# Attention with unnormalised probabilities: sums of two heads spread by TensorE, evictions in another order, rows issued by ScalarE

## The chip, the cores and the metric

The program runs on the 8 cores of one Trainium2 chip. Each core computes 128 of the 1024 positions and loads what it needs for itself; there is no exchange between cores. The metric is the device time of the slowest core, in microseconds, as a median of several runs.

## The reference, cut to what matters

Two layers over x (1024 x 1024), float32. The change lies in layer 0's attention:

```
def _forgetting_attention(h, w_in, b_f, w_o):
    proj = h @ w_in                                   # q, k, v of 16 heads of 64, and 16 gates
    logf = jax.nn.log_sigmoid(proj[..., 3 * D_ATT:] + b_f)
    F = jnp.cumsum(logf, axis=1)
    ...
        s = jnp.einsum('bqhd,bkhd->bhqk', qi, k) * scale
        s = s + Fi[..., None] - F_k[:, :, None, :]
        s = jnp.where(kpos[None, :] <= qpos[:, None], s, NEG)
        p = jax.nn.softmax(s, axis=-1)
        return jnp.einsum('bhqk,bkhd->bqhd', p, v)
    ...
    return o @ w_o
```

Around it: a modulated norm ahead, whose shifts, scales and gates come from `c_act @ ada_w` (112 rows of 128 x 1024 in all, called rows below), the gated residual, a gated ConvFFN, then layer 1 with a window of 128 keys, its ConvFFN, and a final norm.

## The kernel before

A core holds the normed input H (1024 features by 1024 positions) and computes q for its own 258 positions (the layer after it looks back), k and v for all 1024. float32 is carried as a high and a low part (`fp32r`), so a product is three matmuls. The code is written engine by engine; each engine runs its list in order, and semaphores join them.

The attention is 48 units: head h = n // 3, third r = n % 3 of the 258 queries (86 rows). For unit n:
- TensorE: `scores(n)` (4 matmuls of up to 512 keys and one that adds the causal mask) into one of two pairs of banks;
- VectorE: `maxima(n)` (L1369) adds the head's bias row and takes the maximum, and negates it;
- ScalarE: `exponentials(n)` (L1042) writes Pr and the sums dn;
- VectorE: `reciprocal(n)`; then `normalise(n)` multiplies Pr (86 x 1024) by it, on ScalarE (L1052), in the tail on VectorE (L1382);
- TensorE: `turn(n)` (L726), 8 transposes of 86 x 128; ScalarE `turned_high` (L1059) and VectorE `turned_low` (L1389) bring them to PT;
- TensorE, once for each head: `values(h)`; ScalarE `low_values` (L1068) copies a half to tmpO, VectorE `add_values` (L1395) adds both into O. The second half of the next `turn` writes the bank that `add_values` reads, and waits for it (o_add).

`fillers(n)` puts the q, k and v projections ("ops") of the later heads between these, in three parts a, b, c: TensorE's unit is turn(n), a, scores(n+2), b, values (where n % 3 is 2), c. Two banks alternate between ops; op o starts when op o-2 is evicted, by ScalarE `project_high` and VectorE `project_low`. The fillers reach to unit 38; the units from 39 on are the tail, where `keep_busy` puts four products of no use ahead of each turn. The first matmul tiles of the output projection (`out_steps`, m = 0 and 1, k = 0 to 6) stand in units 46 and 47, the rest behind.

VectorE also forms a dot product for each row (`dot_rows`, L1284): 63 of them in units 0 to 38, from three places (`ada_raw`). SP issues the rows' loads (`load_row`, L496) in one list with the weight tiles (`load`, L520): a tile's load waits until GpSimd has split the tile that had its place, and the rows behind it in the list wait too. ScalarE issues the bias rows (L1035: one row of 4 KB to 86 partitions); that of head h+2 goes out behind the last exponential of head h.

Behind the output projection GpSimd splits the weights of the first ConvFFN (L602).

Of the kernel before, what the change touches and what calls it, by code (L numbers as in the profile page):

```python
# [120 lines left out]
EARLY_OPS, EARLY_UNITS, FILL_UNITS, DOT_UNITS = 19, 5, 39, 39  # L121
# [16 lines left out]
def op_bank(o):  # L138
    return [6, 7, 2, 3, 4, 5, 0, 1, 6, 7, 2, 3, 4][o] if o < START_OPS - 1 else 6 + o % 2

# [54 lines left out]
def normalise_on_dve(n):  # L195

    return in_tail(n)


def normalised(n, dve):  # L200
    return sum(normalise_on_dve(i) == dve for i in range(n))


# [4 lines left out]

def outputs_at(n):

    i = n - (UNITS - UNITS_G)
    if 0 <= i < UNITS_G // 2:
        return [i]
    return [KT - 2] if i == UNITS_G // 2 + 1 else []
# [68 lines left out]
def program(nc, x_t, c_row, ada_t, mod_b, gains, w_z, w_stream, b_f, sinks, conv, ident, causal, pad, valid,  # L283
            alibi, out_t):
    ctx = ExitStack()
    with ctx:
# [18 lines left out]
        bias = [at(f"bias{i}", [P, T], F32, kb) for i, kb in enumerate((193, 180.75))]  # L305
# [69 lines left out]
        dn = at("dn", [P, 2], F32, CB + 7.46875)  # L375
        rd = at("rd", [P, 2], F32, CB + 7.5)
# [6 lines left out]
        tmpO = at("tmpO", [P, W], F32, CB + 7.75)  # L383

# [36 lines left out]
        bias_in = [sem(f"bias_in{i}") for i in range(2)]  # L421
        s_ps, s_max, nm_done, p_exp, rd_done = (sem(s) for s in ("s_ps", "s_max", "nm_done", "p_exp", "rd_done"))
        p_readyA, p_readyD = sem("p_readyA"), sem("p_readyD")
# [78 lines left out]
        def _(sp):  # L502
# [51 lines left out]
            j = ADA0 + 3  # L554
# [11 lines left out]
            for t in range(T_OUT_A, TILES):  # L566
# [52 lines left out]
        def _(pe):  # L619
# [32 lines left out]

            def project(o, k):

                kind, pg, part, t = op_kind(o)
                if k == 0:
# [51 lines left out]
            def turn(n):  # L708

                dve = normalise_on_dve(n)  # L710
# [121 lines left out]
            for n in range(UNITS):  # L832
# [7 lines left out]
                for s in a:  # L840
                    project(*s)
                if not in_tail(n):
# [5 lines left out]
                if tail and n + 1 < UNITS:  # L848
                    turn(n + 1)
                if n >= UNITS - 2:  # L850

                    pe.wait_ge(p_exp, UNITS - 1)
                    out_steps(0, n - (UNITS - 2), range(KT - 1))
# [5 lines left out]
            keep_busy(6, 0, 7)  # L859
# [97 lines left out]
        def _(act):  # L957
# [76 lines left out]
            def load_bias(h):  # L1034
                act.dma_start(bias[h % 2][0:QR], dF[h:h + 1, :].partition_broadcast(QR)[:, 0, :]).then_inc(bias_in[h % 2], 16)  # L1035

            def exponentials(n):
                act.wait_ge(nm_done, n + 1)
                if n >= 2:
                    act.wait_ge(tp_ps, n - 1)  # L1040
                keys = keys_of(n)
                A(Pr[0:QR, n % 2, 0:keys], banks2(2 * (n % 2))[0:QR, 0:keys], ACT.Exp,  # L1042
                  bias=nm[0:QR, n % 2:n % 2 + 1], accum_out=dn[0:QR, n % 2:n % 2 + 1]).then_inc(p_exp, 1)
                h, r = divmod(n, QT)
                if r == QT - 1 and h + 2 < NH:
                    load_bias(h + 2)

            def normalise(n):
                i = n % 2
                act.wait_ge(rd_done, n + 1)  # L1050
                keys = keys_of(n)
                A(Pr[0:QR, i, 0:keys], Pr[0:QR, i, 0:keys], ACT.Identity, scale=rd[0:QR, i:i + 1]).then_inc(p_readyA, 1)  # L1052
# [16 lines left out]

            def out_high(hp):  # L1070
                act.wait_ge(o_add, 2 * hp + 2)
                A(Os[:, hp, 0, :], O[:, hp, :], ACT.Copy).then_inc(os_hi, 1)

            for o in range(2, START_OPS):
                if o == START_OPS - 1:
# [5 lines left out]
                    normalise(0)  # L1081
# [657 lines left out]
```

## Time and profile before

| | us |
|---|---|
| median of 3 runs | 832.29 (832.1 to 832.92) |
| the profiled execution | 832.95 |
| its span, slowest core (core 2) | 831.2 |
| spans of the 8 cores | 821.5 to 831.2 |

The span runs from the first to the last instruction of the slowest core; 1.75 us of the profiled execution lie around it. Busy shares are averages over stages with different limits. The clock columns give the share of TensorE's full clock that was granted; it has two levels, 1.2 and 2.4 GHz.

### The profile page before, as it was taken

To read this page: it belongs to the slowest core of one execution; us is meant where nothing else is said; L and a number is where in the kernel's file an instruction comes from. 1 tells how busy PE (TensorE), PEld (TensorE's weight loads), DVE (VectorE), ACT (ScalarE), POOL (GpSimd) and SP (SyncE) were. 2 spreads that over 40 slices of the span, in tenths; PEclk is the share of its full clock that TensorE was granted. 3 is DMA by queue.
4 is the path that set the end of the run, shared out by engine and by line. 5 is a ranking of instruction groups with operands and counts; after the bars stand their busy time and mean duration, and the time that the engine had idled before them with its cause. 6 is when DMAs were issued, how large, how long until landed. Compare 5 with 4: busy or idle time off the path is not lost.

```text
span 831.2 us, 15294 instructions; the slowest of 8 cores (821.5 to 831.2 us)
## 1 busy us (share of the span) xinstructions
PE 774.9 (93%) x5871; PEld 719.7 (87%) x5871; DVE 564.7 (68%) x1160; ACT 409.1 (49%) x786; POOL 344.5 (41%) x443
## 2 busy tenths in 40 slices
PE   7599998999899899997899999999999999999996
PEld 5368787897788779976899999999999999999996
DVE  1797587788888788887546987777675284566401
ACT  4535364455555555564355766665444762333300
POOL 0003454047305522208793999999996000000000
PEclk9989999999999989999899999999999999999998
DMA  8961345556555664518540866766988995699900
GB/s 242 340 212 52 124 142 184 180 181 206 172 177 162 193 191 150 170 48 294 199 177 13 298 227 204 247 229 209 302 303 257 322 334 188 190 334 325 347 11 26
DMA packets 48760, 169.61 MB, mean 204 GB/s; under 512 B 5680, under 2 KB 8112, under 8 KB 48560
## 3 DMA queue, kind: packets, MB, share of 16 engines
q1 hardware_dynamic: 46760, 161.63, 59.5%
q10 hardware_dynamic: 1928, 7.00, 2.7%
q8 instruction: 47, 0.77, 0.4%
q14 instruction: 25, 0.20, 0.1%
HBM read 168.03 MB, written 0.59 MB: 203 GB/s over the span
## 4 chain that ended last, share of the span: by engine, by line
PE 50%; POOL 18%; DVE 12%; DMA 9%; issue 7%; ACT 4%; SPq 1%; DVEq 0%; ACTq 0%; POOLq 0%
PE banks L626 46%; POOL splB L602 15%; DMA ada_first<-in_ada_t 3%; DVE ada_first L1284 2%; DMA bias<-scratch_f 2%; DMA ada_raw<-in_ada_t 2%; DVE banks L1369 2%; PE banks L726 2%; POOL splA L602 2%; DMA rawA<-in_w_stream 1%; DVE ada_raw L1284 1%; ACT K L1025 1%; POOL splA L598 1%; DVE X L1309 1%; PE banks L641 1%
## 5 line engine op out<-in xcount | busy, mean ns | idle before, releaser
L602 POOL TENSOR_TENSOR splB<-rawB,splB 128x256 fp32r<-128x256 f32 x248 | 226.0, 949 | 20.5 <-ACT splB L968 19.9
L1284 DVE CUSTOM_DVE_ANT_0 ada_raw<-ada_raw,cb,modb 128x1024 f32<-128x1024 f32 x96 | 133.4, 1394 | 8.3 <-DMA ada_raw<-in_ada_t 8.0
L598 POOL TENSOR_SCALAR splA<-rawA 128x256 fp32r<-128x256 f32 x80 | 38.5, 507 | 223.8 <-PE banks L626 192.6
L626 PE MATMUL banks<-H,splA 128*128 128x512 f32 (+1 forms) x576 | 128.1, 368 | 0.4 <-POOL splA L602 0.4
L626 PE MATMUL banks<-H,splB 128*128 128x258 f32 x1056 | 126.8, 282 | 1.4 <-DVE cG L1538 0.7
L626 PEld LDWEIGHTS banks<-H,splB 128*128 128x128 f32 x1056 | 126.2, 189 | 1.8 <-issue 0.9
L626 PEld LDWEIGHTS banks<-H,splA 128*128 128x128 f32 x576 | 95.6, 194 | 16.2 <-issue 1.0
L1042 ACT ACTIVATE Pr<-banks,nm 86x1024 f32<-86x1024 f32 (+1 forms) x48 | 51.8, 1080 | 93.8 <-DVE nm L1371 93.8
L626 PE MATMUL banks<-splA,H 128*128 128x256 f32 x672 | 92.9, 290 | 5.1 <-DVE splA L1279 4.7
L626 PEld LDWEIGHTS banks<-splA,H 128*128 128x128 f32 x672 | 85.6, 194 | 7.7 <-DVE splA L1279 5.4
L968 ACT ACTIVATE splB<-rawB 128x1024 fp32r<-128x1024 f32 x71 | 74.5, 1052 | 22.9 <-DMA rawB<-in_w_stream 21.5
L626 PE MATMUL banks<-H2B,rawC 128*128 128x130 f32 x704 | 79.3, 275 | 1.1 <-DVE cG L1538 0.7
L626 PEld LDWEIGHTS banks<-H2B,rawC 128*128 128x128 f32 x704 | 78.9, 190 | 1.5 <-issue 0.9
L1369 DVE CUSTOM_DVE_ANT_0 banks<-banks,bias 86x1024 f32<-86x1024 f32 (+1 forms) x48 | 56.7, 1182 | 15.1 <-PE banks L704 11.5
L626 PE MATMUL banks<-hid,splB 128*128 128x256 f32 x528 | 64.2, 283 | 1.4 <-POOL splB L602 1.4
L626 PEld LDWEIGHTS banks<-hid,splB 128*128 128x128 f32 x528 | 63.6, 192 | 1.9 <-POOL splB L602 1.8
L602 POOL TENSOR_TENSOR splA<-rawA,splA 128x256 fp32r<-128x256 f32 x80 | 64.3, 834 | 1.7
L1454 DVE SCALAR_TENSOR_TENSOR X<-banks,mods,X 128x258 f32<-128x258 f32 (+3 forms) x32 | 13.3, 418 | 74.4 <-PE banks L626 74.3
L726 PE MATMUL banks<-id_f,Pr 86*128 86x86 f32 x369 | 38.2, 244 | 20.5 <-DVE O L1395 12.6
L726 PEld LDWEIGHTS banks<-id_f,Pr 86*128 86x128 f32 x369 | 34.0, 144 | 24.8 <-DVE O L1395 13.6
L626 PE MATMUL banks<-K,Q 128*86 128x512 f32 x192 | 53.7, 404 | 0.3 <-DVE K L1351 0.3
L1059 ACT ACTIVATE PT<-banks 128x688 fp32r<-128x688 f32 x48 | 35.8, 746 | 31.0 <-PE banks L726 30.2
(144 smaller groups left out, 1199.5 us busy)
## 6 DMA issues: line engine op xcount, KB each, us to landing
ada_raw<-in_ada_t SPq DMA_DIRECT2D x96, 512.0 KB, 6.6
rawC<-in_w_stream SPq DMA_DIRECT2D x82, 512.0 KB, 12.8
rawB<-in_w_stream SPq DMA_DIRECT2D x78, 512.0 KB, 5.6
rawA<-in_w_stream SPq DMA_DIRECT2D x22, 512.0 KB, 6.6
ada_first<-in_ada_t SPq DMA_DIRECT2D x8, 1024.0 KB, 16.8
bias<-scratch_f ACTq DMA_DIRECT2D x15, 344.0 KB
X<-in_x_t SPq DMA_DIRECT2D x4, 1024.0 KB, 15.3
X<-in_x_t SPq DMA_DIRECT2D x1, 1032.0 KB, 10.3
```

What stands on the lines that cost most here:

```text
L598: last = pool.tensor_scalar(to[:, 0, q], raw[:, q], 1.0, 1.0, ALU.mult, ALU.mult)
L602: last = pool.tensor_tensor(to[:, 1, q], raw[:, q], to[:, 0, q].bitcast(F32), ALU.subtract)
L626: last = pe.matmul(dst, stat, mov, start=start, stop=stop)
L641: pe.matmul(bank(b, lo, lo + P), mean_w[:], mean_w[:], start=True, stop=True)
L726: last = pe.transpose(bank(b + kt // 4, kt % 4 * QR, kt % 4 * QR + QR), Pr[0:QR, n % 2, kt * P:kt * P + P], id_f[0:QR, 0:QR])
L968: A(split_slot(t)[:, 0], raw, ACT.Copy).then_inc(w_hiA, 1)
L1025: last = A(K[0:64, slot, e, part * HALF:part * HALF + HALF], PS[64 * e:64 * e + 64, b, :], ACT.Copy)
L1042: A(Pr[0:QR, n % 2, 0:keys], banks2(2 * (n % 2))[0:QR, 0:keys], ACT.Exp, bias=nm[0:QR, n % 2:n % 2 + 1], accum_out=dn[0:QR, n % 2:n % 2 + ...
L1059: A(PT[:, 0, :, r * QR:r * QR + QR].rearrange("p (b i) q -> p b i q", b=2), PS[:, turn_bank(n):turn_bank(n) + 2, 0:4 * QR].rearrange("p b ...
L1284: V_.tensor_tensor_reduce(raw, raw, cb[:], 1.0, modb[:, b:b + 1], ALU.mult, ALU.add, mods[:, b:b + 1]).then_inc(ada_step, 1)
L1369: V_.tensor_tensor_reduce(s, s, bias[h % 2][0:QR, 0:keys], 1.0, NEG, ALU.add, ALU.max, mx[0:QR, i:i + 1]).then_inc(s_max, 1)
L1454: V_.scalar_tensor_tensor(XS[stage][:, m, :], bank(first + m % banks, 0, N_IN[stage]), mods[:, gate + m:gate + m + 1], src[:, m], ALU.mult ...
```

## The change

It has six parts.

1. Pr is turned as the exponential leaves it; `normalise` and its semaphores go. dn and rd hold 6 sums at a time, of two heads (a pair p). Once for each pair VectorE takes 6 reciprocals, ScalarE's `spread(p)` writes them over 64 columns (6 ACTIVATEs of 86 x 64 into rd_wide), TensorE's `reciprocals_across(p)` turns those by 3 matmuls into a filler bank, and VectorE's `divide(p)` multiplies O by them. Their places are units 7, 13, 18, 24, 30 and 36 for the first six pairs, behind part a, in the bank that the next op will use; the last two pairs stand at the end.
2. In a unit, ScalarE and VectorE take the evictions of part c behind the next unit's turned tile, and those of part b behind `low_values` and `add_values`.
3. ScalarE issues 60 of the rows: one behind each exponential, and one behind the next turned tile where a unit has two dots.
4. The bias of head 15 goes to a place of its own (that of `ada_raw` 0), at unit 38.
5. The fillers end at unit 37 in place of 38; `keep_busy` in the tail is 1 in place of 4.
6. Units 46 and 47 take k = 0 to 5 of the output projection; k = 6 stands behind `values(15)`.

```
-EARLY_OPS, EARLY_UNITS, FILL_UNITS, DOT_UNITS = 19, 5, 39, 39
+EARLY_OPS, EARLY_UNITS, FILL_UNITS, DOT_UNITS = 19, 5, 38, 39
+LAST_BIAS_UNIT = 38
...
+def bias_slot(h):
+    return 2 if h == NH - 1 else h % 2
...
+def recip_place(p):
+    return next((n, fillers(n)[0][-1][0]) for n in range(UNITS_P * (p + 1), UNITS)
+                if fillers(n)[0] and 2 <= fillers(n)[0][-1][1] < KT - 1)
...
             for n in range(UNITS):
-                for _ in range(min(sum(dots(n)), ADA_FFN - j)):
-                    load_row(sp, j)
-                    j += 1
...
                 for j in rows_after(t):
+                    if j == ADA_FFN:
+                        sp.wait_ge(s_max, UNITS)
...
+            def reciprocals_across(p):
+                pe.wait_ge(rd_spread, p + 1)
+                b = recip_bank(p)
+                for r in range(QT):
+                    last = pe.matmul(bank(b, r * QR, r * QR + QR), rd_wide[r][0:QR], id_f[0:QR, 0:QR], start=True, stop=True)
+                last.then_inc(recip_ps, 1)
...
+                if k == 0 and o - 1 in RECIP_OPS:
+                    pe.wait_ge(o_div, RECIP_OPS.index(o - 1) + 1)
...
                 if in_tail(n) and n + 2 < UNITS:
-                    keep_busy(b, 0, 4)
-                pe.wait_ge(p_readyD if dve else p_readyA, normalised(n, dve) + 1)
+                    keep_busy(b, 0, 1)
+                pe.wait_ge(p_exp, n + 1)
...
+                if n in RECIP_UNITS:
+                    p = RECIP_UNITS.index(n)
+                    pe.wait_ge(pj_lo, RECIP_OPS[p])
+                    reciprocals_across(p)
...
+            def spread(p):
+                act.wait_ge(rd_done, p + 1)
+                if p:
+                    act.wait_ge(recip_ps, p)
+                for e in range(2):
+                    for r in range(QT):
+                        last = A(rd_wide[r][0:QR, HD * e:HD * e + HD], mean_w[0:QR, 0:HD], ACT.Identity,
+                                 scale=rd[0:QR, p % 2, QT * e + r:QT * e + r + 1])
+                last.then_inc(rd_spread, 1)
...
+            c = []
             for n in range(UNITS):
+                turned_high(n)
+                if n:
+                    next_rows(dots(n - 1)[1])
+                if n % UNITS_P == UNITS_P - 2 and n < UNITS - 2:
+                    spread(n // UNITS_P)
+                for o in ended(c):
+                    project_high(o)
                 a, b, c = fillers(n)
-                turned_high(n)
                 for o in ended(a):
                     project_high(o)
-                if n + 1 < UNITS and not normalise_on_dve(n + 1):
-                    normalise(n + 1)
                 if n + 2 < UNITS:
                     exponentials(n + 2)
-                for o in ended(b):
-                    project_high(o)
+                next_rows(dots(n)[0])
+                if n == LAST_BIAS_UNIT:
+                    act.wait_ge(ada_step, ADA_FFN - 1)
+                    load_bias(NH - 1)
...
                 if n % QT == QT - 1:
                     low_values(n // QT)
-                for o in ended(c):
+                for o in ended(b):
                     project_high(o)
...
+            def divide(p):
+                dve.wait_ge(o_add, 2 * p + 2)
+                dve.wait_ge(recip_ps, p + 1)
+                b = op_bank(RECIP_OPS[p] + 1) if p < KT - 2 else 3 - (p - KT + 2)
+                V_.scalar_tensor_tensor(O[:, p, :], bank(b, 0, W), float(D), O[:, p, :], ALU.mult, ALU.mult).then_inc(o_div, 1)
```

VectorE's list from the maxima of one unit to the turned tile of the next, in unit 14, before (ISA on `bias` is `maxima`, on `ada_raw` a dot, `O` is `add_values`, `PT` is `turned_low`):

```order
L1369 ISA banks,mx<-banks,bias_60 86x1024
L1369 ISA mx 86x1
L1371 TENSOR_SCALAR nm<-mx 86x1
L1284 ISA ada_raw_64,mods<-ada_raw_64,cb,modb 128x1024
L1284 ISA mods 128x1
L1376 RECIPROCAL rd<-dn 86x1
L1346 SCALAR_TENSOR_TENSOR Q<-banks,Q 64x258 x4
L1395 TENSOR_TENSOR O<-banks,tmpO 64x258
L1284 ISA ada_raw_65,mods<-ada_raw_65,cb,modb 128x1024
L1284 ISA mods 128x1
L1389 TENSOR_TENSOR PT<-banks,PT 128x8x86
```

and of the change, in the same unit:

```order
L1424 ISA banks,mx<-banks,bias_60 86x1024
L1424 ISA mx 86x1
L1426 TENSOR_SCALAR nm<-mx 86x1
L1337 ISA ada_raw_67,mods<-ada_raw_67,cb,modb 128x1024
L1337 ISA mods 128x1
L1453 TENSOR_TENSOR O<-banks,tmpO 64x258
L1399 SCALAR_TENSOR_TENSOR Q<-banks,Q 64x258 x4
L1337 ISA ada_raw_68,mods<-ada_raw_68,cb,modb 128x1024
L1337 ISA mods 128x1
L1447 TENSOR_TENSOR PT<-banks,PT 128x8x86
```

The reciprocal has gone, and the add stands ahead of the four evictions of q.

ScalarE's list in units 14 to 16 of the change (`PT` is `turned_high`, `Pr` the exponential, `tmpO` `low_values`, `rd_wide` the spread):

```order
L1065 DMA bias_60<-scratch_f 86x1024
L505 DMA ada_raw_66<-in_ada_t 128x1024
L1054 ACTIVATE K<-banks 64x512 x2
L1085 ACTIVATE PT<-banks 128x8x86
L505 DMA ada_raw_67<-in_ada_t 128x1024
L1102 ACTIVATE rd_wide_143<-mean_w,rd 86x64
L1102 ACTIVATE rd_wide_144<-mean_w,rd 86x64
L1102 ACTIVATE rd_wide_145<-mean_w,rd 86x64
L1102 ACTIVATE rd_wide_143<-mean_w,rd 86x64
L1102 ACTIVATE rd_wide_144<-mean_w,rd 86x64
L1102 ACTIVATE rd_wide_145<-mean_w,rd 86x64
L1074 ACTIVATE Pr,dn<-banks,nm 86x896
```

A row stands right behind a bias row in the one list, and the spread stands between a turned tile and the next exponential.

TensorE's list in unit 18 of the change, from turn(18) to the turn behind it:

```order
L745 MATMUL banks<-id_f,Pr 128x86 x7
L633 MATMUL banks<-splA,H 128x256 x12
L668 MATMUL banks<-id_f,rd_wide_143 128x86
L668 MATMUL banks<-id_f,rd_wide_144 128x86
L668 MATMUL banks<-id_f,rd_wide_145 128x86
L633 MATMUL banks<-K,Q 86x512 x4
L724 MATMUL banks<-causal_r,id_r 86x86
L633 MATMUL banks<-splA,H 128x256 x24
L745 MATMUL banks<-id_f,Pr 128x86 x8
```

Before, the scores followed the 12 matmuls of part a directly; three products of the spread sums now stand between, and they wait for the eviction of the op that ended in unit 17.

## Rows read from the trace of the kernel before

**Rows 1.** Core 2: stretch, length, busy of PE, PEld, DVE, ACT, POOL; PEclk, DMA share, GB/s.

```profile
92.00:160.00 68.00, 62.74 (x399) 53.51 (x398) 48.68 (x99) 37.34 (x64) 28.98 (x48) 0.97 0.52 168
230.00:300.00 70.00, 65.04 (x454) 58.54 (x455) 55.00 (x113) 38.15 (x70) 25.53 (x40) 0.95 0.58 181
372.00:410.00 38.00, 30.33 (x212) 26.87 (x212) 28.70 (x54) 16.71 (x31) 33.29 (x55) 0.87 0.76 258
450.00:600.00 150.00, 148.03 (x1236) 147.43 (x1235) 118.18 (x183) 95.00 (x148) 147.32 (x158) 1.00 0.72 234
```

**Rows 2.** Waits of TensorE, 95 to 360 us: total, times, longest.

```profile
PE banks L726 <- DVE O L1395: 12.0, 5, 3.5
PE banks L726 <- ACT Pr L1052: 1.3, 1, 1.3
```

**Rows 3.** Timeline of TensorE: start, length, line, operation, idle before and releaser.

```profile
141.54 1.61 PE L626 MATMUL banks<-splA,H 128*128 128x256 f32 x12
146.99 0.44 PE L726 MATMUL banks<-id_f,Pr 86*128 86x86 f32 x3 [3.54 <-DVE O L1395]
147.22 2.72 PE L626 MATMUL banks<-splA,H 128*128 128x256 f32 x12
```

**Rows 4.** Timeline of VectorE ahead of two of the five waits of rows 2.

```profile
144.73 1.28 DVE L1284 CUSTOM_DVE_ANT_0 ada_raw<-ada_raw,cb,modb 128x1024 f32<-128x1024 f32 x1 [3.97 <-DMA ada_raw<-in_ada_t]
207.78 1.74 DVE L1346 SCALAR_TENSOR_TENSOR Q<-banks,Q 64x258 fp32r<-64x258 f32 x4 [1.29 <-ACT Q L1020]
```

**Rows 5.** Timeline of SP's queue ahead of the first.

```profile
125.73 12.64 SPq L520 DMA_DIRECT2D rawA<-in_w_stream  x3
138.42 1.38 SPq L496 DMA_DIRECT2D ada_raw<-in_ada_t  x3
```

**Rows 6.** Groups of ScalarE and VectorE, 95 to 372 us: busy, mean ns; idle before.

```profile
L1052 ACT ACTIVATE Pr<-Pr,rd 86x1024 f32<-86x1024 f32 (+1 forms) x39 | 43.3, 1110 | 1.5 <-DVE rd L1376 1.4
L1059 ACT ACTIVATE PT<-banks 128x688 fp32r<-128x688 f32 x39 | 29.1, 746 | 25.7 <-PE banks L726 25.0
L1030 ACT ACTIVATE V<-banks 128x128 fp32r<-128x128 f32 x48 | 10.4, 269 | 3.5 <-PE banks L626 3.4
L1284 DVE CUSTOM_DVE_ANT_0 ada_raw<-ada_raw,cb,modb 128x1024 f32<-128x1024 f32 x63 | 82.1, 1304 | 8.3 <-DMA ada_raw<-in_ada_t 8.0
L1389 DVE TENSOR_TENSOR PT<-banks,PT 128x688 fp32r<-128x688 f32 x39 | 34.1, 874 | 8.0 <-ACT PT L1059 7.3
L1356 DVE TENSOR_TENSOR V<-banks,V 128x128 fp32r<-128x128 f32 x48 | 11.7, 285 | 4.3 <-ACT V L1030 4.3
```

**Rows 7.** Timelines in the tail: SP's queue, TensorE, ScalarE.

```profile
371.26 4.31 SPq L520 DMA_DIRECT2D rawB<-in_w_stream  x8
374.64 1.10 PE L641 MATMUL banks<-mean_w 128*128 128x128 f32 x8
380.72 1.14 PE L626 MATMUL banks<-K,Q 128*86 128x512 f32 x4
388.07 0.38 ACT L1068 ACTIVATE tmpO<-banks 64x258 f32<-64x258 f32 x1 [3.83 <-PE banks L626]
396.80 1.41 PE L726 MATMUL banks<-id_f,Pr 86*128 86x86 f32 x8 [3.55 <-DVE Pr L1382]
408.92 0.76 PE L726 MATMUL banks<-id_f,Pr 86*128 86x86 f32 x8
412.06 2.07 PE L626 MATMUL banks<-PT,V 128*128 128x258 f32 x16
415.96 18.13 PE L626 MATMUL banks<-Os,splB 128*128 128x258 f32 x150 [0.28 <-DVE Os L1400]
```

**Rows 8.** The chain: the load of the last head's bias.

```profile
375.65 18.55 DMA bias<-scratch_f
```

**Rows 9.** A bias load alone on the DMA engines (columns as in rows 1).

```profile
134.00:139.00 5.00, 4.55 (x35) 3.88 (x34) 3.99 (x9) 3.84 (x6) 4.92 (x8) 1.00 0.13 52
```

**Rows 10.** The page, DMA issues: count, KB each, median us to landing.

```profile
ada_raw<-in_ada_t SPq DMA_DIRECT2D x96, 512.0 KB, 6.6
```

More of the change, by code:

```diff
@@ L192, in in_tail @@
     return n >= TAIL
[L195 to L201, printed above, removed]
 def turn_bank(n):
     return 6 if in_tail(n) and (n - TAIL) % 2 else 4
+UNITS_P = 2 * QT
+def recip_place(p):
+    return next((n, fillers(n)[0][-1][0]) for n in range(UNITS_P * (p + 1), UNITS)
+                if fillers(n)[0] and 2 <= fillers(n)[0][-1][1] < KT - 1)
+RECIP_UNITS, RECIP_OPS = zip(*(recip_place(p) for p in range(KT - 2)))
 def outputs_at(n):
     i = n - (UNITS - UNITS_G)
-    if 0 <= i < UNITS_G // 2:
+    if 0 <= i < KT - 2:
         return [i]
-    return [KT - 2] if i == UNITS_G // 2 + 1 else []
+    return []
 def dots(n):
@@ L304, in program @@
         PT = at("PT", [P, 2, KT, W], F32R, 164.5)
-        bias = [at(f"bias{i}", [P, T], F32, kb) for i, kb in enumerate((193, 180.75))]
+        bias = [at(f"bias{i}", [P, T], F32, kb) for i, kb in enumerate((193, 180.75, 201.25))]
+        dn = at("dn", [P, 2, UNITS_P], F32, 180.625)
+        rd = at("rd", [P, 2, UNITS_P], F32, 180.6875)
         O = at("O", [P, KT, W], F32, 184.75)
@@ L849, in _ @@
                     turn(n + 1)
+                if n == UNITS - 1:
+                    pe.wait_ge(p_exp, UNITS)
+                    reciprocals_across(KT - 2)
                 if n >= UNITS - 2:
                     pe.wait_ge(p_exp, UNITS - 1)
-                    out_steps(0, n - (UNITS - 2), range(KT - 1))
+                    out_steps(0, n - (UNITS - 2), range(KT - 2))
                 if n % QT == QT - 1:
@@ L857, in _ @@
                     project(*s)
-            keep_busy(6, 0, 7)
+            reciprocals_across(KT - 1)
+            for m in range(2):
+                out_steps(0, m, (KT - 2,))
+            keep_busy(6, 0, 5)
             for m in range(KT):
@@ L1417, in _ @@
                     maxima(1)
-                    reciprocal(0)
-            reciprocal(1)
+            c = []
             for n in range(UNITS):
-                a, b, c = fillers(n)
                 if in_tail(n) and n + 2 < UNITS:
                     maxima(n + 2)
-                if in_tail(n - 1) and n + 1 < UNITS:
-                    reciprocal(n + 1)
-                if n + 1 < UNITS and normalise_on_dve(n + 1):
-                    normalise(n + 1)
                 if n % QT == 0 and in_tail(n - 1):
@@ L1430, in _ @@
                 turned_low(n)
+                for o in ended(c):
+                    project_low(o)
+                a, b, c = fillers(n)
                 for o in ended(a):
                     project_low(o)
+                if n in RECIP_UNITS:
+                    divide(RECIP_UNITS.index(n))
                 if not in_tail(n):
@@ L1435, in _ @@
                 dot_rows(min(1, dots(n)[0]))
-                if not in_tail(n):
-                    reciprocal(n + 2)
-                for o in ended(b):
-                    project_low(o)
-                dot_rows(dots(n)[0] - min(1, dots(n)[0]))
+                if n % UNITS_P == UNITS_P // 2 and n < UNITS - UNITS_P:
+                    reciprocal(n // UNITS_P)
                 if n % QT == QT - 1 and not in_tail(n):
                     add_values(n // QT)
-                for o in ended(c):
+                for o in ended(b):
                     project_low(o)
@@ L1447, in _ @@
                     out_low(hp)
+            reciprocal(KT - 1)
+            divide(KT - 2)
+            out_low(KT - 2)
             add_values(NH - 1)
+            divide(KT - 1)
             out_low(KT - 1)
```

56 lines of the change are left out of this document (29 added, 27 removed).

## The prediction

> **What bounds the kernel now.** I read the stages first. In the filler units, 92 to 372 us, TensorE is busy for 93% of the time, and the stretches 92 to 160 and 230 to 300 were granted 0.97 and 0.95 of the full clock [rows 1]. In the tail, 372 to 410, it is busy for 30.3 of 38 us at 0.87. The waits then say what it lacks: 12.0 us of the filler units go to five waits of a turn for `add_values`, and 1.3 to the first turn, which waits for ScalarE's normalise [rows 2]. The timeline of VectorE tells two causes apart. Ahead of the wait of 3.54 us it stood 3.97 us for a row of `ada_raw` [rows 3, 4]: SP's queue had spent 12.64 us on three weight tiles, and the row's load was issued behind them, at 138.42 [rows 5]. Ahead of another, the add stood behind four evictions of q: 1.29 us until ScalarE had done its half, and 1.74 [rows 4]. The long waits also cost clock: the same 12 matmuls took 1.61 us before the wait and 2.72 behind it [rows 3], the lower of the two levels. In the tail one wait of 3.55 us stands out [rows 7], for the last head's bias, which took 18.55 us to come [rows 8]. Behind the attention GpSimd's splits set the pace, busy 147 of 150 us [rows 1]. They start when the output projection gives the places back, so what the attention saves moves everything behind it.
>
> **The filler units, part by part.** The part that goes: of the 12.0 us I take 11.0. The add now stands ahead of the evictions of part b and no reciprocal stands ahead of it, and rows are no longer behind tiles; one short wait of the five has neither cause. The first turn's 1.3 goes with the normalise. With the waits the clock comes back: 0.03 x 68 + 0.05 x 70 = 5.5 us. Sum 17.8.
>
> ScalarE gives up 39 x 1.11 = 43 us [rows 6] and VectorE a reciprocal for each unit. Neither is the bound, and I give nothing for it here. ScalarE's spread, 48 ACTIVATEs of at most 0.27 us each (the 128x128 copy [rows 6]), costs 1.6 us at most in one unit of six. It lies in the time in which ScalarE waits for the maxima. The 60 issues of rows lie behind a running exponential or a turned tile; if they did not, they would cost 60 x 0.46 (three rows in 1.38 us on SP [rows 5]), 28 us of an engine that frees 43.
>
> What is added on TensorE's path: six times three products of the spread sums. Eight turns of 86 x 86 take 0.76 us, so three take 0.3 [rows 7]; four plain float32 products took 1.10, so three take 0.8. The operands are plain float32 as in the latter, only narrower: 0.7, and 6 x 0.7 = 4.2 us (1.8 to 5.0).
>
> Ahead of three of the six (units 7, 18 and 30) TensorE waits for the eviction of the op that ended in the part c before. That eviction now stands behind the turned tile: 0.75 on ScalarE, 0.87 on VectorE, then two pieces of 0.285, 2.2 us behind the turn [rows 6]. TensorE covers 1.6 of it with its 12 matmuls of part a [rows 3]. So it waits 0.6 us where VectorE is on time, and 1.9 where a row's dot (1.3 us [rows 6]) stands ahead. I take 1.3, near the middle, for a dot ends each of these units' predecessors: 3.9 us (1.8 to 5.7). Queued behind on TensorE are the scores, and VectorE's `divide` and maxima wait with them. The other places (13, 24, 36) fall within an op whose predecessor was evicted a part earlier: nothing. For evictions that come later in other units I take 0.7, since two banks leave the next op as cover, 24 matmuls or 3.2 us [rows 3]; nothing to 2.
>
> Filler units: 17.8 - 4.2 - 3.9 - 0.7 = 9.0 us gained.
>
> **The tail.** SP issues the first output tile when the fillers have ended, at 371.26; the last turn starts at 408.92 [rows 7]: 37.7 us for nine units. In them lie the wait of 3.55 for the bias and 0.13 x 38 = 4.9 of clock [rows 1]. Without these a unit takes (37.7 - 3.55 - 4.9) / 9 = 3.25 us. The change has ten units in its tail, 32.5 us. VectorE loses a reciprocal and a normalise from each; I take nothing for that, since at the end of each head ScalarE stands for `values` (3.83 us [rows 7]) before it may evict the next turned tile, and that lap keeps its length (bound above: 0.9 x 10 = 9 us gained).
>
> The clock: with one useless product in place of four, TensorE does less in its waits; I take 3 us lost, against 4.9 before (0 to 10). The bias: it is issued behind the exponential of unit 40, which stands behind the eviction of the last filler, some 4 us behind the end of the fillers, as before (375.65 against 371.26). The same flood of eight tiles is in the queues. With 18.55 us it lands at 22.5; the maxima of unit 45 want it some 6.6 units in, at 21.5. So its own place moves the load one unit ahead but does not hide it: 1 us remains. Tail: 32.5 + 3 + 1 = 36.5, 1.2 us gained. Unit 38's scores, turn and values (1.14 + 0.76 + 2.07 [rows 7]) were ahead of 371.26 and are now counted in the ten units: 4.0 us more.
>
> The end: two sets of products of sums, 1.4, and a `divide` between the add and the last `Os`, 0.4 (between the pieces of 0.285 and 1.3 [rows 6]); the six matmuls of k = 6 that now fill this wait give back 6/150 x 18.13 = 0.7. Cost 1.1.
>
> **Sum.** 9.0 + 1.2 + 4.0 - 1.1 = 13.1 us. The span of 831.2 becomes 818.1; with 1.75 around it 819.85; the execution was 0.66 above the median of the runs: 819.2. I forecast 819.
>
> **Rules of the Trainium skill on moved loads.** The row of the queue shows a load that was late because it was issued late [rows 5], and that is gone when another engine issues it. The Trainium skill, DMA: Bandwidth & Descriptors, section Issuing engines are not separate DMA queues, says that loads of all issuers share the same 16 DMA engines, and that a second issuer saves the time of issuing and nothing else. The trace agrees as to the sharing: in the flood of SP's tiles ScalarE's bias was slow [rows 8]. By it alone the rows would arrive no earlier, and the sum would be the second rival's.
>
> **Rivals.**
> First, slower: a row is held up behind a bias row in ScalarE's one list. A bias load keeps only 0.13 of the DMA engines, 2 of 16, busy at 52 GB/s [rows 9], so its 344 KB take 6.6 us alone and up to 18.55 in a flood [rows 8]. A row's landing takes 6.6 [rows 10]. VectorE comes back to a place after three rows, 63 rows in 39 units of 7.1 us (92 to 372): 13.2 us. The two together need 13.2: no slack. For it: the order puts a row right behind each bias. Against it: the bias has two engines to itself while no tile is loaded, and the 6.6 of a row holds its own share of flood. Each miss costs what the wait at 147 did, 3.54 and half of 5.5: 6.3 us. From three such misses in the twelve loads on the gain is gone; with five it is 819 + 31 = 850. The Trainium skill, same page, section Queues, rings and completion order, says that each issuer has one ring on each DMA engine, in whose order descriptors start, and that the engine takes the rings in turn. The trace agrees as to the turns, by the same load. Two loads on ScalarE's ring no row here shows. By that rule a row waits for the whole of a bias on two engines, where before it took turns with it.
> Second, no change: rows arrive no earlier from another queue. Then VectorE's 8.0 us for rows [rows 6] stay, with two waits like that of rows 3 (7.1 us) and the 5.5 of clock: 819 + 12.6 = 831.6.
> Third, TensorE falls to the lower level for most of the tail. A unit holds 1.14 + 0.3 + 0.76 + 0.7 = 2.9 us of work at the full clock, and 2.9 x 2.72 / 1.61 = 4.9 at the lower one, 1.65 over its 3.25. Five units cost 8, of which 3 are counted: 824. Before, a turn took 1.41 in place of 0.76 in just such a stretch [rows 7].
> Fourth, better: VectorE's freed 9 us in the tail count, and the sums wait only 1.8 + 1.8: 819 - 9 - 4.5 = 805.5.
>
> **How the numbers follow.** The forecast has 0.62; with the bounds above its own range is 811 to 827. The slow rival has 0.11, no change 0.04, the low clock 0.13, the better case 0.10. From 805 to 829 about 0.18 is left out: the slow rival, no change, and a little of the better one. A difference of 0.2%, 1.7 us, is about what can be told from no change. Faster: 0.62 + 0.13 + 0.10 = 0.85; same 0.04; slower 0.11.
>
> **What would show it.** Right: the waits of a turn for the add fall from 12.0 us to under 3; VectorE's wait for rows falls from 8.0 us to under 2; the stretches 92 to 160 and 230 to 300 show a clock of 0.99 or more; TensorE waits 0.6 to 1.9 us ahead of the products of sums in three units; the last head's bias still ends a wait, of about 1 us; the fillers end near 358. Wrong: VectorE waiting for rows behind each bias; a clock under 0.85 over the tail; GpSimd's first split of the ConvFFN starting no earlier.

## The result: 1.0% slower, and the profile after

| | us |
|---|---|
| median of the change, 4 runs | 840.58 (840.06 to 841.08) |
| median of before in the same rounds | 832.19 |
| ratio | 1.0096, 95% interval 1.0079 to 1.0113 |
| profiled execution, span of its slowest core (core 5) | 840.06, 838.3 |
| spans of the 8 cores | 830.0 to 838.3 |

The forecast was 819 (805 to 829). The three marks that the prediction used tell where the miss lies. SP issues the first output tile, which is the end of the fillers, at 382.70 where 358 was forecast and 371.26 stood before [rows 7]. From there to the last turn it takes 32.8 us where 36.5 was forecast. What follows is as long as before but for 0.6 us. So the tail came out better than forecast, and the whole miss lies in the filler units, which end 24.7 us later than forecast.

Stages of core 5 after (columns as in [rows 1]):

```profile
92.00:160.00 68.00, 63.05 (x395) 53.03 (x394) 47.76 (x91) 29.05 (x59) 29.89 (x48) 0.97 0.60 168
230.00:300.00 70.00, 64.41 (x468) 58.21 (x468) 53.41 (x103) 28.16 (x63) 25.50 (x40) 0.99 0.57 172
300.00:350.00 50.00, 45.79 (x309) 40.66 (x308) 35.32 (x70) 20.60 (x47) 9.31 (x13) 0.93 0.48 138
384.00:416.00 32.00, 24.97 (x187) 21.83 (x186) 23.98 (x46) 20.10 (x40) 26.26 (x48) 0.95 0.77 266
450.00:600.00 150.00, 148.21 (x1237) 147.62 (x1236) 115.92 (x188) 92.83 (x149) 140.06 (x153) 1.00 0.67 221
```

ScalarE, which gave up the normalise, is busy for 29 us of the first stretch in place of 37 [rows 1], and TensorE no more than before. The clock that should have come back is at 0.97, 0.99 and 0.93. The waits of TensorE, 92 to 372 us (total, times, longest):

```profile
PE banks L745 <- DVE O L1453: 11.2, 8, 2.8
PE banks L633 <- DVE K L1404: 2.5, 2, 1.8
PE banks L633 <- DVE V L1409: 1.9, 4, 0.8
PE banks L633 <- DVE PT L1447: 1.7, 1, 1.7
PE banks L745 <- DVE PT L1447: 1.6, 1, 1.6
PE banks L668 <- DVE V L1409: 1.5, 2, 0.8
```

The turns still wait 11.2 us for the add (12.0 before [rows 2]), now in eight places in place of five, and evictions have been added: 20.4 us in all. The waits of ScalarE in the same stretch show a releaser that the list of before did not have at all, `mods`, the result of VectorE's dot:

```profile
ACT tmpO L1094 <- DVE mods L1337: 9.1, 9, 3.1
ACT V L1059 <- DVE mods L1337: 6.0, 9, 1.5
ACT rd_wide L1102 <- DVE mods L1337: 5.3, 4, 2.4
ACT PT L1085 <- DVE mods L1337: 4.1, 9, 0.5
ACT K L1054 <- DVE mods L1337: 2.0, 4, 0.6
```

These are 26.5 us in 35 places. They are not all waiting: for 14.7 of them the row's own issue, about 0.4 us each time, stands in ScalarE's line, and 11.8 are the hold ahead of the issues.

The copy to tmpO, the evictions, the spread and the turned tile need no dot. The row's load that stands ahead of them in ScalarE's list does: `load_row` waits until VectorE has used up the row whose place the new one takes. In one place all the links can be seen. VectorE, ScalarE and TensorE, 118 to 126 us:

```profile
119.02 0.15 DVE L1426 TENSOR_SCALAR nm<-mx 86x1 f32<-86x1 f32 x1
121.55 1.52 DVE L1337 CUSTOM_DVE_ANT_0 ada_raw<-ada_raw,cb,modb 128x1024 f32<-128x1024 f32 x1 [2.38 <-DMA ada_raw<-in_ada_t]
123.91 0.42 DVE L1453 TENSOR_TENSOR O<-banks,tmpO 64x258 f32<-64x258 f32 x1 [0.83 <-ACT tmpO L1094]
...
119.20 1.11 ACT L1074 ACTIVATE Pr<-banks,nm 86x1024 f32<-86x1024 f32 x1 [3.00 <-DVE nm L1426]
123.12 0.33 ACTq L505 DMA_DIRECT2D ada_raw<-in_ada_t  x1
123.50 0.38 ACT L1094 ACTIVATE tmpO<-banks 64x258 f32<-64x258 f32 x1 [3.09 <-DVE mods L1337]
...
124.39 0.44 PE L745 MATMUL banks<-id_f,Pr 86*128 86x86 f32 x3 [2.83 <-DVE O L1453]
```

Read it from the top. The dot waits 2.38 us for its row and ends at 123.09. Only then, at 123.12, can ScalarE issue its row, and only behind that comes `low_values`, 3.09 us after ScalarE had nothing else to do. The add waits for `low_values`, and the turn 2.83 us for the add. The row itself was late: the chain that ended last names its transfer, and two more like it, each issued 1.2 us behind a bias row.

```profile
106.97 14.56 DMA ada_raw<-in_ada_t
198.77 11.52 DMA ada_raw<-in_ada_t
263.90 13.58 DMA ada_raw<-in_ada_t
```

So there are two suspects in one list, and the experiments have to tell them apart.

### The profile page after: what moved, and what is told of

It reads as the page before. It is cut to its first block, busy times and chain, and to the rows that moved or that the text cites. A ratio compares the mean times of both kernels' runs of the same rounds, so it can differ in the third digit from the quotient of the medians.

```text
span 838.3 us, 15298 instructions; the slowest of 8 cores (830.0 to 838.3 us)
## 1 busy us (share of the span) xinstructions
PE 778.1 (93%) x5875; PEld 719.3 (86%) x5875; DVE 557.4 (66%) x1119; ACT 382.6 (46%) x795; POOL 344.5 (41%) x443
## 4 chain that ended last, share of the span: by engine, by line
PE 48%; POOL 15%; DVE 14%; issue 8%; ACT 7%; DMA 7%; ACTq 1%; SPq 0%; DVEq 0%; POOLq 0%
PE banks L633 42%; POOL splB L609 15%; DMA ada_raw<-in_ada_t 5%; DVE banks L1424 3%; DVE ada_raw L1337 2%; DVE ada_first L1337 2%; DMA X<-in_x_t 2%; PE banks L745 2%; ACT Pr L1074 2%; ACT K L1054 1%; PE banks L648 1%; DVE X L1362 1%; ACTq L505 1%; DVE K L1404 1%; ACT rd_wide L1102 1%
## 5 line engine op out<-in xcount | busy, mean ns | idle before, releaser
L605 POOL TENSOR_SCALAR splA<-rawA 128x256 fp32r<-128x256 f32 x80 | 43.3, 567 | 231.7 <-PE banks L633 209.7
L1447 DVE TENSOR_TENSOR PT<-banks,PT 128x688 fp32r<-128x688 f32 x48 | 41.9, 872 | 17.2 <-ACT PT L1085 16.5
L745 PE MATMUL banks<-id_f,Pr 86*128 86x86 f32 x369 | 37.5, 240 | 13.4 <-DVE O L1453 11.8
L745 PEld LDWEIGHTS banks<-id_f,Pr 86*128 86x128 f32 x369 | 33.2, 141 | 17.5 <-DVE O L1453 13.3
## 6 DMA issues: line engine op xcount, KB each, us to landing
rawC<-in_w_stream SPq DMA_DIRECT2D x82, 512.0 KB, 12.5
```

What stands on the lines that cost most here:

```text
L605: last = pool.tensor_scalar(to[:, 0, q], raw[:, q], 1.0, 1.0, ALU.mult, ALU.mult)
L745: last = pe.transpose(bank(b + kt // 4, kt % 4 * QR, kt % 4 * QR + QR), Pr[0:QR, n % 2, kt * P:kt * P + P], id_f[0:QR, 0:QR])
L1447: V_.tensor_tensor(low, PS[:, b:b + 2, 0:4 * QR].rearrange("p b (i q) -> p b i q", q=QR), high.bitcast(F32), ALU.subtract).then_inc(pt_lo, 1)
```

## The experiments

**Theory A**: ScalarE stands, in its one list, for a dot that the work behind does not need. **Rival B**: the evictions behind the turned tile and the add come too late. **Rival C** (the first rival of the prediction): a row behind a bias row on ScalarE's queue lands late. Ratios are to the kernel before, run on the same chip in the same rounds; one hundredth is 8.3 us.

**Rows back on SP.** The change with part 3 alone undone: `load_row(act, ...)` goes from ScalarE's list, and

```
+            j = ADA0 + 3
...
+                for _ in range(min(sum(dots(n)), ADA_FFN - j)):
+                    load_row(sp, j)
+                    j += 1
```

> The changed kernel with the rows issued by SP again, in the order of before; the rest as changed. Theory A (ScalarE, in its one list, stands until VectorE has done the dot whose place the next row takes, and low_values, the turned tile and the evictions behind it come late): the waits for VectorE's dots (25 us on ScalarE) go, the last filler ends some 15 to 20 us earlier than 382.7, and the time is 820 to 826. Theory B (evictions behind the turned tile and the add come too late, TensorE waits for banks): little changes, 836 to 841. Theory C (a row that follows a bias row on ScalarE's ring lands late): VectorE's wait for rows was 4.3 us, so at most 6 us come back, 834 to 838.

Measured: 827.86, ratio 0.9949 (0.9926 to 0.9973). Undoing one part turns 1.0% slower into 0.5% faster. No wait of ScalarE for `mods` is left. The time lies between what A (820 to 826) and what C (834 to 838) expected, so either may hold; B is out as the main cause.

**Old order of the evictions**, rows left on ScalarE (part 2 undone: part b ahead of `low_values` and the add, part c at the unit's end).

> The changed kernel with the evictions of parts b and c where they stood before; rows still issued by ScalarE. Theory A: low_values stands even later, behind the evictions of b too, so the time is the same or longer, 840 to 850. Theory B: the waits of TensorE for K and V evictions (5.9 us) and for the products of sums (1.5 us) go, 830 to 834. Theory C: no change, 840.

Measured: 843.0, 1.0115 (1.0077 to 1.0153), not to be told from the change. B falls.

**The kernel before with its rows on ScalarE** (part 3 alone: `next_rows` behind the turned tile and behind the exponential, nothing else).

> The kernel before with one part of the change alone: ScalarE issues the 60 rows, at the same places in its list as in the change. Theory A: slower than before by 10 to 25 us, 842 to 857, since here normalise stands behind the waits too. Theory B: faster than before, since the waits behind SP's tiles go (two of 3.5 us and their clock), 820 to 826. Theory C: slower by a few us, 833 to 838, with VectorE waiting for rows in most heads.

Measured: 851.37, 1.021 (1.017 to 1.0249). The part costs the kernel before 2.1%. Its longest group of waits is a normalise standing for a dot:

```profile
ACT Pr L1048 <- DVE mods L1291: 24.9, 15, 2.6
```

**Rows later in ScalarE's list.** The row behind the exponential goes to the unit's end, the one behind the turned tile goes ahead of the next exponential. Then each of the two moves alone.

```
-                if n:
-                    next_rows(dots(n - 1)[1])
...
+                if n:
+                    next_rows(dots(n - 1)[1])
                 if n + 2 < UNITS:
                     exponentials(n + 2)
-                next_rows(dots(n)[0])
...
                     out_high(hp)
+                next_rows(dots(n)[0])
```

> The changed kernel; ScalarE still issues the rows, but where it has nothing waiting: the first of a unit at the unit's end behind low_values and the evictions, the second just ahead of the next exponential, where ScalarE stands for the maxima anyway. Theory A: the hold is gone, and so is the queueing behind SP's tiles: 815 to 824, not slower than with the rows on SP. Theory B: 838 to 841. Theory C: the ring is the same and each row is issued later, so VectorE's wait for rows grows from 4.3 us to 8 or more: 840 to 848.

> The change with one edit: the row behind each exponential is issued at the unit's end, behind low_values and the evictions; the row behind the turned tile stays. Theory A (ScalarE stands in a row's wait for the dot): of its 25 us of such waits those ahead of low_values (8.7) and of the turned tile (4.1) and some of those ahead of v (5.1) are the first row's, so somewhat over half of the 12.7 us between the change and the run with both moved comes back: 832 to 836, and the waits ahead of the copy to tmpO go. Rival: only the second row's hold matters, because it delays the spread and the exponential: 838 to 842. Rival C (rows land late behind a bias row): 840 or more, since this row goes out later still.

> The change with the other edit alone: the row behind the turned tile is issued just ahead of the next exponential, behind the spread and the evictions; the row behind the exponential stays. Theory A: the waits ahead of the spread (5.3) and of v (part of 5.1) and k (2.0) go, somewhat under half of 12.7 us: 833 to 837. Rival: the first row's hold alone costs, being ahead of low_values and so of the add: 839 to 842. Together this run and the one with the first row moved should give back 12.7 us if the holds add up.

Measured: both 827.89, 0.9935 (0.9914 to 0.9957); the first alone 829.48, 0.9975 (0.9962 to 0.9988); the second alone 836.43, 1.0056 (1.004 to 1.0072). Against 1.0096 the first gives 1.2%, the second 0.4%, both 1.6%: they add up. The same engine issues the same loads, later, and the time falls. That is A, and against C, by which a row that goes out later lands later. The sizes were not all as A expected: both together came out above its 815 to 824, the first alone below its 832 to 836.

**Rows where no wait can hold anything.** Both rows of a unit go out in the next unit, just ahead of the exponential, which has to wait for maxima that VectorE does behind those dots.

```
-                if n:
-                    next_rows(dots(n - 1)[1])
...
+                if n:
+                    next_rows(sum(dots(n - 1)))
                 if n + 2 < UNITS:
                     exponentials(n + 2)
-                next_rows(dots(n)[0])
```

> The change with both rows of a unit issued in the next unit just ahead of its exponential. The exponential waits for the maxima, and in VectorE's list those stand behind both dots, so no row can hold ScalarE for longer than the exponential would be held anyway. Theory A: the waits of ScalarE for a dot, still 4.2 us ahead of the turned tile where the first row went out at the unit's end, fall to about nothing; 822 to 828. Theory C (rows on ScalarE's ring land late behind a bias row): going out later by a turned tile and more they land later, VectorE's wait for rows rises above the 8.7 us of that run, and the time is 829 or more.

Measured: 825.55, 0.992 (0.9899 to 0.9941). ScalarE has no wait for `mods` left. VectorE's wait for rows did rise, as C had it, but the time did not.

```profile
DVE ada_raw L1336 <- DMA ada_raw<-in_ada_t: 10.2, 6, 3.1
```

**A bias on more engines.** [rows 9] showed a bias load on 2 of 16 DMA engines. In the change a row issued within 9 us behind a bias takes 10.3 us to land (median of 257 on the eight cores, 100 to 360 us), any other 3.7. The edit loads ten partitions more, which nobody reads; the second run has both cures.

```
-                act.dma_start(bias[b][0:QR], dF[h:h + 1, :].partition_broadcast(QR)[:, 0, :]).then_inc(bias_in[b], 16)
+                act.dma_start(bias[b][0:96], dF[h:h + 1, :].partition_broadcast(96)[:, 0, :]).then_inc(bias_in[b], 16)
```

> The change with one edit: a bias row is loaded to 96 partitions in place of 86 (the rows 86 to 95 are never read). A load of 86 partitions keeps 2 of the 16 DMA engines busy; in the change a row issued within 9 us behind a bias on ScalarE's queue takes 10.3 us (median of 257 on eight cores), any other 3.7. The Trainium skill, DMA: Bandwidth & Descriptors, section Why a DMA increments its semaphore by 16 and not by 1, says that the number of engines is the largest up to 16 that divides the partitions, so 96 should give 16. Rows stay where the change issues them. Theory A alone (ScalarE stands for a dot that is late only because VectorE does other things first): the holds stay, 836 to 841. Theory C joined to A (the dot is late because its row, or one before it, was held behind a bias on two engines, and ScalarE's list carries that on): rows behind a bias land in about 4 to 5 us, ScalarE's waits for the dot fall from 25 us by half or more, 826 to 833.

> Both cures: rows issued ahead of the next exponential, and a bias to 96 partitions. With the rows there VectorE waited 10.2 us for rows on its slowest core, and rows behind a bias took 10.0 us. Theory C joined to A: these waits fall below 5, TensorE's waits for the add fall with them, 820 to 824.5. Theory A alone (nothing left to hold ScalarE, landing times hidden): 825.5 within 1.

Measured: on the change alone 838.51, 1.0077 (1.0061 to 1.0093); with the rows ahead of the exponential **819.74, 0.985 (0.9835 to 0.9866)**. The DMA issues of the change, and of the run with the bias edit alone, from the pages of their profiles (count, KB each, median us to landing):

```profile
ada_raw<-in_ada_t ACTq DMA_DIRECT2D x60, 512.0 KB, 7.3
bias<-scratch_f ACTq DMA_DIRECT2D x15, 344.0 KB
```

```profile
ada_raw<-in_ada_t ACTq DMA_DIRECT2D x60, 512.0 KB, 4.2
bias<-scratch_f ACTq DMA_DIRECT2D x15, 384.0 KB, 4.3
```

The rows behind a bias now take 4.6 us, so the suspected mechanism of C is real and was cured, and yet the change gains 0.2% at most: its interval overlaps that of the change, so even that is not shown. What C costs there is hidden by what A costs: the waits of ScalarE for `mods` go on (this run's core 2):

```profile
ACT rd_wide L1102 <- DVE mods L1337: 6.0, 5, 2.4
ACT V L1059 <- DVE mods L1337: 6.0, 9, 1.5
ACT PT L1085 <- DVE mods L1337: 4.1, 9, 0.5
ACT tmpO L1094 <- DVE mods L1337: 3.4, 7, 0.7
```

Once A is cured, the bias is worth 0.7% (0.992 to 0.985), and this version beats both kernels. TensorE's waits for the add in it (core 4) are where the prediction wanted them:

```profile
PE banks L745 <- DVE O L1452: 3.0, 4, 1.3
PE banks L668 <- DVE V L1408: 2.0, 3, 0.7
```

**The bias edit elsewhere**: on the kernel before, and on the change with its rows on SP.

> The kernel before with a bias to 96 partitions and nothing else. Before, the last head's bias took 18.55 us and ended a wait of 3.55 us in the tail, and rows issued while a bias was under way took 8.1 us against 4.2. If the two engines were the cause of both: 826 to 830. Rival: the flood of tiles is the cause of the one and the tiles' waits in SP's queue of the other, 831 to 833.

> The change with the rows on SP as before and a bias to 96 partitions. With rows on SP alone 827.9, VectorE waiting 6.4 us for rows. If a bias on two engines delays SP's rows too (7.8 us against 4.2): 823 to 826.5. Rival: on SP what delays them is the tile ahead in the queue: 827 to 829.

Measured: 824.70, 0.9913 (0.9897 to 0.9929), and 823.32, 0.9886 (0.9869 to 0.9904). Of the 7 us that the kernel before gains, nearly all lie in its tail (table below), where [rows 8] showed the bias of 18.55 us. In the same flood of tiles the last head's bias of 96 partitions lands after 7.1 to 9.3 us on the eight cores, and no wait of VectorE ends with it any more. So the 86 partitions were the larger cause and the flood the smaller: a bias of 96 takes 4.3 us in the median of all.

**Wait or issue?** On the version of 0.985, the change's two places hold first only issues (a small store that nothing waits for), then only the waits for the dots, then both; the rows' own loads stay ahead of the exponential.

```
+                    act.wait_ge(ada_step, ...)
+                    act.dma_start(dJ[sent[0]], id_f[:, 0:16]).then_inc(junk, 16)
```

> On the fastest version so far (rows ahead of the next exponential, bias to 96 partitions, 819.7 us): at the change's two places of ScalarE's list stand 60 issues of a small store that nothing waits for (128 pieces of 64 bytes to scratch memory), without any wait for a dot. It has the issues' own time at these places, 60 x 0.34 = 20 us of ScalarE, and no hold. If the wait for the dot is the cost: 819 to 822. If the issue itself at these places is the cost: 832 or more.

> The counterpart: on the same version, at the change's two places stand only the waits for the dots that the change's rows have there, with no issue behind them; the rows are issued ahead of the next exponential as in that version. If the wait for the dot is the cost: 830 to 838, most of the way from 819.7 to the 838.5 of the change with a bias to 96 partitions. If the issue itself is the cost: 820 to 823. If each has a part, both runs lie between, and their losses should add up to about 18.8 us.

> Waits and small stores together at the change's two places, on the same fast version. Alone the stores cost 0.3% and the waits 0.8% against 0.985, where 2.3% lie between that version and the change with a bias to 96 partitions. In the run with stores alone a store went out at 120.24 us while the exponential begun at 120.23 was running; in the change a row went out at 123.12, with ScalarE idle, as the dot it waited for ended at 123.09. If an issue is free only because nothing holds it until the engine runs dry, both together cost more than the two alone: 833 to 839 on a chip with a kernel before of 832 to 834. Rival: the losses only add, 828 to 831, and the rest is due to the rows' own landing (they go out earlier in the change).

Measured: issues 822.22, 0.9881 (0.9845 to 0.9917); waits 827.39, 0.9929 (0.9902 to 0.9956); both 842.0, 1.0123 (1.0104 to 1.0142). Against 0.985 that is 0.3, 0.8 and 2.7%. The interval of the issues overlaps that of 0.985 (0.9835 to 0.9866), so a cost of plain issues is not shown. The two together cost more than the sum of the two, by the medians more than twice it, and more than expected (833 to 839); the rows' own issues stand in the list as well. Waits alone cost less than the 830 to 838 that theory A had expected. Where the two meet is seen in ScalarE's timeline. With issues alone:

```profile
120.23 1.11 ACT L1076 ACTIVATE Pr<-banks,nm 86x1024 f32<-86x1024 f32 x1 [3.01 <-DVE nm L1438]
120.24 0.33 ACTq L1143 DMA_DIRECT2D scratch_j<-id_f  x1
121.25 0.19 ACT L1076 ACTIVATION_READ_ACCUMULATOR Pr<-banks,nm 86x1 f32 x1
121.49 0.39 ACT L1096 ACTIVATE tmpO<-banks 64x258 f32<-64x258 f32 x1
```

and with the wait ahead of the issue, with the end of VectorE's dot:

```profile
118.42 1.11 ACT L1076 ACTIVATE Pr<-banks,nm 86x1024 f32<-86x1024 f32 x1 [3.00 <-DVE nm L1439]
119.43 0.19 ACT L1076 ACTIVATION_READ_ACCUMULATOR Pr<-banks,nm 86x1 f32 x1
119.51 0.08 DVE L1350 DVE_READ_ACCUMULATOR2_ANT mods<- 128x1 f32 x1
119.62 0.33 ACTq L1144 DMA_DIRECT2D scratch_j<-id_f  x1
120.00 0.38 ACT L1096 ACTIVATE tmpO<-banks 64x258 f32<-64x258 f32 x1 [0.38 <-DVE mods L1350]
```

An issue that need not wait goes out at 120.24 beside the exponential begun at 120.23, and the copy to tmpO follows the exponential at once. The held one waits for the dot, which ends at 119.59, and goes out at 119.62, when the exponential too is over; its 0.33 us stand in line, and what is named a wait of 0.38 for the dot is the issue. This is the rule and not one place: without the waits 59 of the 60 stores go out while ScalarE is running something (core 7), with them 4 of 60 (core 4), and of the change's 60 rows 7 (core 5). That the two cost more together than apart fits this; the size was not worked out.

**Two smaller terms**, on the same version: the products of the spread sums behind the scores, and `keep_busy` 4 in the tail.

> On the same version: the products of the spread sums stand behind the scores in place of ahead of them. TensorE's wait for the eviction of v ahead of them (2.0 us in three units) is then covered by the scores (1.1 us each): 817.5 to 819.5. Rival: the divide and the op that follows it come later by as much, and nothing is gained: 819 to 821.

> On the same version: four products of no use ahead of each turn of the tail, as before the change. The tail's half-clock stretch (3.4 us on every core with one product; none in the kernel before with a bias to 96 partitions) should go if the four keep the clock: 818 to 819.5. Rival: they stand in TensorE's way, as the tail's turns wait little: 820 to 823.

Measured: 818.9, 0.9828 (0.9805 to 0.9851), its interval overlapping that of 0.985, so a gain is not shown; and 823.92, 0.988 (0.986 to 0.99), slower by 0.3%, with intervals that just touch and a tail 3.2 us longer in the table below.

**Part 2 with the rows on SP**: both undone.

> The change with the rows issued by SP as before and with the evictions in the order of before: parts 3 and 2 undone, the rest kept. Against the run with only the rows on SP (827.9) it prices part 2. If the new order gives what the prediction counted on (an add no longer behind evictions, most of the 12.0 us of waits for the add), this is slower by 3 to 8 us, 831 to 836. Rival: the evictions' order is worth nothing, as what they gain at the add they lose at the next op: 826 to 829.5.

Measured: 829.28, 0.9966 (0.9949 to 0.9983), against 0.9949 with the new order. The intervals overlap: the worth of the new order is not shown.

The stages of the runs, means over the eight cores. The fillers go from the first exponential to SP's first output tile, the tail from there to the last turn; "idle" is the time of the fillers in which no matmul ran, "low" the time in them at the lower of the two clock levels. In us:

| kernel | fillers | idle | low | tail |
|---|---|---|---|---|
| before | 270.3 | 12.1 | 6.6 | 38.0 |
| before, bias 96 | 269.0 | 11.4 | 5.5 | 31.1 |
| the change | 283.5 | 21.1 | 8.0 | 32.9 |
| the change, bias 96 | 282.5 | 19.4 | 9.7 | 32.5 |
| rows on SP | 268.0 | 10.1 | 2.4 | 32.6 |
| rows ahead of the exponential | 267.6 | 10.0 | 2.2 | 33.2 |
| the same, bias 96 | 264.8 | 7.7 | 1.0 | 32.6 |
| with issues only | 265.0 | 7.9 | 1.3 | 32.2 |
| with waits only | 270.2 | 12.1 | 1.8 | 32.5 |
| with both | 284.7 | 20.6 | 12.0 | 32.7 |
| with `keep_busy` 4 | 264.6 | 7.8 | 0.9 | 35.8 |

## Why the prediction was wrong

**The step that failed** is the price of part 3: the issues of rows "lie behind a running exponential or a turned tile; if they did not, they would cost 60 x 0.46 ... of an engine that frees 43". It priced the issue and not the wait that `load_row` puts ahead of it, and it weighed ScalarE's time as a sum, against what the engine frees. But `low_values`, the spread and the evictions stand behind each row in an engine's one list, and TensorE waits for them a few links on. In the change 53 of the 60 issues do not lie beside a running activation, as those 26.5 us show. The stores without waits show that the step would have been nearly right for a plain issue (0.3%, within the noise); waits and issues together cost 2.7%, more than the whole forecast gain of 1.6%. The prediction asked what is queued behind a new wait on TensorE, and did not ask it of ScalarE.

**The account**, core 5 after against the forecast span of 818.1. TensorE's waits in the fillers: 20.4 measured; left over by the forecast were 15.6 (the four groups of before's list, two of them in [rows 2]) - 12.3 + 4.6 = 7.9: +12.5. The clock: before, the fillers spend 10.24 us at the lower level, which is 5.1 lost, and the forecast took back 5.5; after, they spend 13.65 us there, 6.8 lost: 6.8 - 5.1 + 5.5 = +7.2. The products of the sums took 0.8 to 0.9 us a set at the full clock where 0.7 was taken: +0.9. The tail 32.8 - 36.5 = -3.7, the end 0.7 - 1.1 = -0.4, a later first exponential (97.58 for 96.71) +0.9. That makes 835.5 of 838.3; 2.8 us of work in the fillers are not attributed.

The version of 0.985 has a span of 818.1, the very span of the forecast, by chance: its fillers end at 362.30 on its slowest core where 358 was forecast, its tail takes 32.9 us for 36.5, and it has a bias load that the change has not. So some 4 of the 9.0 us forecast for the filler units are not gained even without the hold.

**Filler units.** The waits for the add fell from 12.0 to 11.2 and not to under 3. With the rows on SP they are 3.2, without the holds and with the wider bias 3.0 (each on its slowest core): the forecast size was nearly reached once part 3's hold was gone. VectorE's wait for rows fell from 8.0 to 4.3, not under 2. The 12.0 were not all for parts 2 and 3 to give: with both undone TensorE waits

```profile
PE banks L749 <- DVE O L1454: 6.0, 3, 2.7
```

for the add on that run's slowest core, so the other parts had taken half. The wait ahead of the products of the sums was less than the 1.3 forecast:

```profile
156.82 0.90 PE L668 MATMUL banks<-id_f,rd_wide 86*128 86x86 f32 x6 [0.67 <-DVE V L1409]
```

In the version of 0.985 it is 2.0 us in three units, with 0.7 the longest. The spread's ACTIVATEs took 0.33 us each, where at most 0.27 was taken.

**The tail** was right in sign and too dear: 32.8 us on core 5 against 36.5. The last head's bias ends no wait of VectorE there any more, where 1 us was forecast; the tail of core 5 has 3.4 us at the lower level, which is 1.7 lost, where 3 were forecast. The three products saved were counted as free, and are worth 3.2 us (35.8 against 32.6 in the table). With four of them the tail spends 5.1 us at the lower level, with one 3.4 (means): here they did not hold the clock up. The kernel before with the wider bias, which has four too, spends no time there, so what decides it stays open. The third rival, which had most of the tail at the lower level, is out: 0.95 from 384 to 416 us. **The end** cost 0.7 for 1.1, and the rest moved rigidly: 395.8 us from the first square sum to the end before, 395.7 after. GpSimd's long run of splits behind the output tiles starts at 423.89 where it stood at 416.54 before, which was one of the prediction's signs of being wrong. That these splits set the pace of the rest, as was said, agrees with this and was not tested.

**The rivals.** The first had the side right and its mechanism was there: rows behind a bias took 10.3 us against 3.7, and 8.1 against 4.2 when SP issued them. Its price was not: curing it alone gives 0.2% at most. The Trainium skill, DMA: Bandwidth & Descriptors, section Queues, rings and completion order, says that a DMA engine takes descriptors of one ring in ring order and takes turns between the rings of the issuers. By it a row on ScalarE's own ring waits for the bias ahead of it, and a row of SP takes turns with it; the two pairs of medians lie in that order, though SP's rows stand behind its tiles too. The second rival, rows no earlier from another queue, has some truth: the median landing after is 7.3 us, before 6.6 [rows 10], and rows on SP or ahead of the exponential give ratios whose intervals overlap.

## What to carry to other kernels

When a load moves to a compute engine's list, its wait moves with it: look up what that wait needs, and what stands behind it in the list, and put the load where the engine would wait for something later anyway. An issue that is held costs its wait and its own time; one that is free when the engine reaches it is nearly free. A transfer that shows up on the last chain can be real and yet not worth curing until the hold behind it is gone.

## What the runs showed of the hardware

An issue from ScalarE's list without a wait runs beside the activation ahead of it (120.24 against 120.23 us); held for a dot until that activation is over it adds 0.33 us in line. Sixty such issues alone cost 0.3%, which is within the noise, sixty waits 0.8%, both together 2.7%.

A load of 86 partitions x 4 KB took 18.55 us in a flood of tiles [rows 8] and held up what stood behind it; one of 96 partitions, 12% more bytes, took 7.1 to 9.3 us in the same place, and 4.3 us in the median of all. This one number is worth 0.9% to the kernel before. The 86 partitions kept a share of 0.13 of the DMA engines busy [rows 9]. The Trainium skill, DMA: Bandwidth & Descriptors, section Why a DMA increments its semaphore by 16 and not by 1, says that the engines used are the largest number up to 16 that divides the slowest dimension on both sides of the load. By it that is 2 for 86 and 16 for 96; the share of 0.13 agrees with the first, and the shorter landing with more engines for the second.
